# Handover between two expert stages: one head's queries moved behind it, gelu one group later, first gathers reordered

**Trace summary.** The page is one execution under the profiler, slowest core; times in us unless marked ns, Lnnn a source line. Parts: engine busy times, 40 slices in busy tenths (PEclk is TensorE's granted clock), DMA queues, the critical chain, the costliest instruction groups (busy, mean ns, idle before and its releaser), DMA issues.

```text
span 1967.7 us, 18827 instructions
## 1 busy us (share of the span) xinstructions
PE 1666.2 (85%) x5944; PEld 991.4 (50%) x5944; DVE 1226.0 (62%) x3103; ACT 521.3 (26%) x1229; POOL 1040.3 (53%) x1072
## 2 busy tenths in 40 slices
PE   8999979889999997888599999777778777777876
PEld 7789857566566676556244444323233333333332
DVE  1222136686887767667766565866667666776664
ACT  2241211133565103423122222322221222212221
POOL 0000023544443444336577776677777777777773
PEclk9999989989898998988889999899998989999889
DMA  9536456987775788677799999999999999999996
GB/s 388 199 148 257 150 211 255 361 282 267 240 263 187 280 348 296 234 259 253 272 420 420 419 420 420 402 420 419 419 420 420 419 420 419 420 419 420 420 420 246
DMA packets 165843, 656.89 MB, mean 334 GB/s; under 512 B 18672, under 2 KB 18928, under 8 KB 152944
## 3 DMA queue, kind: packets, MB, share of 16 engines
q0 software_dynamic: 147456, 536.94, 70.1%
q1 hardware_dynamic: 17136, 109.31, 14.2%
q10 hardware_dynamic: 1152, 9.44, 1.3%
HBM read 653.51 MB, written 2.10 MB: 333 GB/s over the span
## 4 chain that ended last, share of the span: by engine, by line
DMA 15%; POOL 11%; PE 11%; DVE 11%; issue 5%; ACT 1%; DVEq 0%; POOLq 0%; SPq 0%; ACTq 0%
DMA V<-peer_v_dram,row_no 10%; PE bank L1171 8%; POOL U L724 6%; POOL V L724 5%; DVE U L1750 5%; DMA U<-peer_u_dram,row_no 5%; PE bank L1121 2%; DMA pw<-peer_w_dram 0%; DVE hot L1713 0%; DVE hot L1715 0%; DVE sel L1717 0%; ACT diag L1370 0%; DVE h L1770 0%; DVE hi L1686 0%; DVE sc_rest L1679 0%
## 5 line engine op out<-in xcount | busy, mean ns | idle before, releaser
L1171 PE MATMUL bank<-V,diag 128*128 128x512 f32 x1520 | 732.9, 639 | 178.9 <-DMA V<-peer_v_dram,row_no 177.0
L724 POOL DMA_INDIRECT U<-peer_u_dram,row_no x512 | 524.5, 1024 | 339.4 <-DVE dot L1750 218.8
L724 POOL DMA_INDIRECT V<-peer_v_dram,row_no x512 | 502.3, 981 | 288.2 <-DVE h L1770 141.1
L1171 PEld LDWEIGHTS bank<-V,diag 128*128 128x128 f32 x1520 | 302.9, 204 | 596.5 <-issue 355.1
L1750 DVE CUSTOM_DVE_ANT_0 U<-U,bank 128x1024 f32<-128x1024 f32 x384 | 445.6, 1216 | 143.5 <-DMA U<-peer_u_dram,row_no 143.4
L817 PE MATMUL bank<-hnT,W 128*128 128x128 f32 (+1 forms) x960 | 229.5, 399 | 6.2 <-DMA W<-w_panels_dram 5.4
L817 PEld LDWEIGHTS bank<-hnT,W 128*128 128x128 f32 x960 | 153.3, 201 | 72.7 <-issue 18.5
L1750 DVE CUSTOM_DVE_ANT_0 U<-U,hp 128x1024 f32<-128x1024 f32 x128 | 155.8, 1219 | 22.3 <-DMA U<-peer_u_dram,row_no 22.1
L1770 DVE SCALAR_TENSOR_TENSOR h<-V,wgt,h 128x1024 f32<-128x1024 f32 x128 | 163.7, 1279 | 0.3
L1417 ACT ACTIVATE gel<-dot 128x4 f32<-128x4 f32 x96 | 19.6, 205 | 499.4 <-DVE dot L1750 499.4
L729 POOL COPY row_no<-eidx 128x16 uint32<-128x16 uint32 x32 | 9.3, 290 | 255.1 <-DVE eidx L1720 255.0
(11 more groups left out here) (215 smaller groups left out, 1847.0 us busy)
## 6 DMA issues: line engine op xcount, KB each, us to landing
W<-w_panels_dram SPq DMA_DIRECT2D x84, 1024.0 KB, 7.8
pw<-peer_w_dram SPq DMA_DIRECT2D x8, 1152.0 KB, 8.3
pw<-peer_w_dram ACTq DMA_DIRECT2D x8, 1152.0 KB, 8.7
U<-peer_u_dram,row_no POOLq DMA_INDIRECT x512, 8.0
V<-peer_v_dram,row_no POOLq DMA_INDIRECT x512, 8.1
h<-x_dram SPq DMA_DIRECT2D x7, 512.0 KB, 10.0
gain<-gains_dram SPq DMA_DIRECT2D x7, 512.0 KB, 12.8
out_dram<-hp SPq DMA_DIRECT2D x4, 512.0 KB, 6.3
```

Of the source, the lines that this page charges most:

```text
L724: pool.indirect_dma_start(dst, None, table, bass.IndirectOffsetOnAxis(ap=row_no[:, slot, e:e + 1], axis=0)).then_inc(signal, 16)
L1171: mm = pe.matmul(bank[:, OUT1[i] + n, :], diag1[:, g % 2, j, :], V1[g % VG][:, j, n * 512:(n + 1) * 512], start=(k == 0 and j == 0), stop= ...
```

**Starting point.**

| what | value |
|---|---|
| time, median of 3 runs (lowest to highest) | 1961.87 us (1961.52 to 1964.13) |
| profiled execution: its own time / span | 1969.42 us / 1967.7 us |
| granted TensorE clock, mean | 0.927 |
| busy PE / DVE / POOL / ACT | 1666.2 / 1226.0 / 1040.3 / 521.3 us |
| DMA over the span | 656.89 MB, 334 GB/s |
| chain that ended last, largest parts | DMA 15%, POOL 11%, PE 11%, DVE 11% |

**Reference program.**

```python
def peer_ffn(hn, w_peer_q, sub_keys, peer_u, peer_v):
    q = (hn @ w_peer_q).reshape(B, S, 8, 2, 128)              # 8 heads, two halves
    sc = jnp.einsum('bshpd,hpkd->bshpk', q, sub_keys)         # 128 keys per half
    half_s, half_i = lax.top_k(sc, 16)
    # sums of all 16 x 16 pairs, expert number = i0 * 128 + i1
    best_s, pos = lax.top_k(cand_s, 16)
    gate = softmax(best_s)
    # per token and head, 16 experts:
    a = gelu(einsum('btd,bted->bte', x, peer_u[expert]))
    out = einsum('bte,bted->btd', gate * a, peer_v[expert])   # summed over heads and experts
```

**Patch.**

`EARLY_HEADS` goes from 2 to 1: the second head's queries and scores leave the first stage; TensorE does them at the head of the second stage's first group, and ScalarE copies them after it has copied tile 1's activations and before that group's gelu. ScalarE's gelu of group G in the first stage moves from the middle of group G to the head of group G+1. GpSimd issues the first six rows of `U1` before its last five gathers of the first stage, as soon as the picks of head 0 are there; buffers `V1` change places so that the first V rows need fewer of the first stage's buffers, and the waits are placed finer.

```diff
-EARLY_HEADS = 2
+EARLY_HEADS = 1
...
-        V1 = [at(f"V1_{g}", [P, GE, D], 88.25 + 16 * g) for g in range(VG)]
+        V1 = [at(f"V1_{g}", [P, GE, D], kb) for g, kb in enumerate((104.25, 120.25, 88.25))]
...  GpSimd
+            picked = next((G + 2, n + 1) for G in range(ALL0) for n in range(4) if ("t1", 0) in BESIDE_DVE[G][n])
+            first_rows = [(g, j) for g in range(AHEAD) for j in range(GE)]
+
+            def rows_in_free_place(now):
+                if now == (picked[0] + picked[1] // 4, picked[1] % 4):
+                    for _ in range(GE + 2):
+                        u_row(*first_rows.pop(0))
...
+                        rows_in_free_place((G, 2 * j))
                         at_least(pool, dots0_done, GE0 * (G - UG0) + j + 1)
                         gather(U0[G % UG0][:, j, :], peer_u, N1 + hd % 2, k * GE0 + j, u0_loaded[G % UG0])
...
+                        rows_in_free_place((G, 2 * j + 1))
                         at_least(pool, row0_added, GE0 * (G - 1 - VG0) + j + 1)
                         gather(V0[:, (G - 1) % VG0, j, :], peer_v, N1 + hd % 2, k * GE0 + j, v0_loaded[(G - 1) % VG0])
...
-            for g in range(AHEAD):
-                for j in range(GE):
-                    if g == 1 and j == 2:
-
-                        pool.wait_ge(dots0_done, (ALL0 - 1) * GE0)
-                    u_row(g, j)
-            pool.wait_ge(dots0_done, ALL0 * GE0)
-            pool.wait_ge(row0_added, ALL0 * GE0)
+            for g, j in first_rows:
+                if (g, j) == (1, 2):
+
+                    pool.wait_ge(dots0_done, (ALL0 - 1) * GE0)
+                u_row(g, j)
             for g in range(NGRP):
                 for j in range(GE):
                     v_row(g, j)
+                    if (g, j) == (0, 0):
+                        pool.wait_ge(dots0_done, ALL0 * GE0)
+                    if (g, j) == (0, 2):
+
+                        pool.wait_ge(row0_added, ALL0 * GE0)
                     if g + AHEAD < NGRP:
                         u_row(g + AHEAD, j)
...  TensorE
             for g in range(NGRP - 1):
                 b, k = divmod(g, NG)
-                hd = b + EARLY_HEADS
+                if g == 0:
+
+                    for p in range(2):
+                        project1(EARLY_HEADS, p)
+                    for part in range(2):
+                        scores1(EARLY_HEADS, part)
+                hd = b + EARLY_HEADS + 1
...  ScalarE
+            def gelus0(G):
+                e = G % NG0 * GE0
+                act.wait_ge(dots0_done, (G + 1) * GE0)
+                act.activation(gel[:, e:e + GE0], dot[:, e:e + GE0], ACT.Gelu).then_inc(gelu0_done, 1)
+
             for G in range(ALL0):
                 hd, k = divmod(G, NG0)
-                e = k * GE0
+                if G:
+                    gelus0(G - 1)
                 if hd + 1 < PH and k == TOPK_AT + 2:
                     soft(hd + 1)
                 beside(BESIDE[G][0])
                 beside(BESIDE[G][1])
-                act.wait_ge(dots0_done, (G + 1) * GE0)
-                act.activation(gel[:, e:e + GE0], dot[:, e:e + GE0], ACT.Gelu).then_inc(gelu0_done, 1)
                 beside(BESIDE[G][2])
...
                 beside(BESIDE[G][3])
+
+            gelus0(ALL0 - 1)
...
             copy_hp1(0)
+            for p in range(2):
+                copy_query1(EARLY_HEADS, p)
+            for part in range(2):
+                copy_scores1(EARLY_HEADS, part)
             for g in range(NGRP):
...
-                hd = b + EARLY_HEADS
+                hd = b + EARLY_HEADS + 1
```

More of the change, by code:

```diff
@@ L730, in take_picks @@
                 stand(pool, picks_taken, q + 1)
[L733 to L749, removed]
             def u_row(g, j):
@@ L766, in v_row @@
                 gather(V1[g % VG][:, j, :], peer_v, b % N1, k * GE + j, v1_loaded[g % VG])
-            for g in range(AHEAD):
-                for j in range(GE):
-                    if g == 1 and j == 2:
-                        pool.wait_ge(dots0_done, (ALL0 - 1) * GE0)
-                    u_row(g, j)
-            pool.wait_ge(dots0_done, ALL0 * GE0)
-            pool.wait_ge(row0_added, ALL0 * GE0)
+            picked = next((G + 2, n + 1) for G in range(ALL0) for n in range(4) if ("t1", 0) in BESIDE_DVE[G][n])
[4 more added lines that the diff above has]
+                        u_row(*first_rows.pop(0))
+            for G in range(ALL0 + 1):
+                if G < ALL0 and G % NG0 == 0:
+                    hd = G // NG0
+                    at_least(pool, row0_added, (hd - 1) * TOPK)
+                    take_picks(hd, N1 + hd % 2)
+                for j in range(GE0):
+                    if G < ALL0:
+                        hd, k = divmod(G, NG0)
+                        rows_in_free_place((G, 2 * j))
+                        at_least(pool, dots0_done, GE0 * (G - UG0) + j + 1)
+                        gather(U0[G % UG0][:, j, :], peer_u, N1 + hd % 2, k * GE0 + j, u0_loaded[G % UG0])
+                    if G:
+                        hd, k = divmod(G - 1, NG0)
+                        rows_in_free_place((G, 2 * j + 1))
+                        at_least(pool, row0_added, GE0 * (G - 1 - VG0) + j + 1)
+                        gather(V0[:, (G - 1) % VG0, j, :], peer_v, N1 + hd % 2, k * GE0 + j, v0_loaded[(G - 1) % VG0])
+            for g, j in first_rows:
+                if (g, j) == (1, 2):
+                    pool.wait_ge(dots0_done, (ALL0 - 1) * GE0)
+                u_row(g, j)
             for g in range(NGRP):
```

**After the run.** The kernel needs nearly the same time, 0.40% more.

The changed kernel takes 1972.5 us (median of 6 runs, 1968.8 to 1973.7) against 1963.9 us (1961.5 to 1967.4, 6 runs) for the kernel before: 1.0040 times the time before, 95% interval 1.0028 to 1.0052. It is slower by 0.4%, some 8 us, where about 4 us (0.2%) faster was forecast.

A forecast was written before the change was run, and what follows sets the result against it. The second expert stage was taken as bound by row gathers filling the DMA engines. A net 1 to 3 us at the handover and 1 to 2 us from the gelu made about 4 us: 1958 us, range 1951 to 1965.

The forecast's parts named there:

- The step that failed: First stage: gelu at the head of the next group frees ScalarE from waits such as 7.9 us; gain 1 to 2 us.
- The bound: Second expert stage: bound by its row gathers, DMA share 1.02 and 418 GB/s for 400 us, bytes unchanged.
- The early rows: Handover: six rows issued from about 946.8 us supply the queue 1.3 us sooner and fill 3.5 us of gaps; up to 5 us.
- What is given back: Handover: second head's later picks (near 988 us) and first mixing matmul (8 us later) leave 1 to 3 us net.
- The way to the other side: Second stage's start: later picks and mixing hold buffers, gathers run dry some 8 us, time 1966 us; slower given 0.18.

**Why the prediction was wrong.**

The cause of the loss is the move of ScalarE's gelu in the first stage. Alone in the kernel before it makes it slower by 0.53% (0.36 to 0.70%; 1974.3 against 1965.2 us); with it put back, the changed kernel takes 1964.6 against 1965.2 us, no difference that can be measured.

**The step that failed** is the one on the gelu: moved to the head of the next group, it was to free ScalarE from waits for dot products and to gain 1 to 2 us. It rested on one wait of ScalarE near 762 us, 7.9 us long, ahead of a norm's square. That wait only changed its cause: with the gelu moved, the square waits 4.8 us for its own input from VectorE, and VectorE is 6.5 us late against the kernel before both at 742 and at 770 us. Where the move acts is the stretch from about 478 to 570 us, where the attention of tiles 1 to 3 passes from TensorE to VectorE to ScalarE and back, with the row work in between. VectorE is busy there for 67.8 of 80.1 us and TensorE for 76.1. In five kernels of which none moves the gelus of this stretch, the work between the same two VectorE instructions takes 80.05 to 80.11 us. With them moved it takes 92.0 us with the gelu moved everywhere (the changed kernel and the move alone), 88.8 us (groups 16 to 27 alone, or 0 to 27) and 83.2 us (from group 16 on). Of TensorE's 11.9 us more, 5.5 are idle time (9.5 for 4.0 us), most of it waiting for VectorE's maxima of the scores (4.7 for 1.3 us), and 6.4 are the same matmuls taking longer: the clock stood at half, 1.2 of 2.4 GHz, for 37.5 us of this stretch where it did for 20.5, a mean of 0.80 for 0.87. Sixteen matmuls that took 5.33 us at the full clock took 7.68.

The two longest waits for the maxima, 1.8 and 2.9 us, held nobody up in themselves: TensorE had come early, and VectorE kept its place through both. What cost time came behind them. Between two instructions of VectorE where TensorE never stood still, the work took 15.9 us for 10.6, since the clock was at half for part of it (0.73 for 1.00 in the mean). With the gelu moved from group 16 on, the same program kept the full clock there and took 11.6 us, and the whole stretch 83.2 us. So 8.8 of the 11.9 us came only where TensorE's clock was at half for longer. That the waits brought it down is read from the traces and was not tested.

The Trainium skill, page "TensorE: Matmul & The Clock Gate", section "What's actually happening", says that the clock has two levels, chosen by how busy TensorE has been of late. The trace agrees on the levels: all granted clocks in it are 0.5 or 1.0. On the cause it agrees in part: with the gelu moved, 1.8 us of waiting end just before the fall at 500.3 us, and 1.4 us of standing still lie before that at 531.0 us, but 8.2 us of idle time in the stretch of another kernel brought no more time at half clock.

It isn't the number of ScalarE's table loads: 15 in this stretch with and without the move, 146 for 143 in the whole kernel. Nor can a gain be seen ahead of the stretch. The instruction at which the stretch begins comes at 474.2 to 481.4 us without moves before group 16, and at 477.3 to 480.6 us with them. ScalarE's waits for dot products are 168 us from 340 to 955 us in the kernel before, but few of them held anybody up: over that time VectorE waited 15.4 us for ScalarE and TensorE 8.7. In the changed kernel it is 16.4 and 3.3 us, and 3.8 of the 16.4 are for the moved gelu, for which VectorE never waited before.

**Open.** Why the early moves and those in the stretch are both needed. That the early ones bring TensorE early into the stretch does not look like the reason: in the one recorded execution of each, it begins at 477.4 us with groups 16 to 27 moved alone and at 478.5 us with groups 0 to 27, and takes 88.8 us in both. Groups 16 to 27 alone cost 0.15% (0.01 to 0.28%), all the others 0.06% (-0.04 to 0.16%), groups 0 to 27 together 0.53% (0.35 to 0.71%). The ten runs with groups 16 to 27 alone lie between 1961.7 and 1973.5 us, the four with every group's gelu moved and nothing else within 2.0 us of each other, so it looks as if the early moves turn a loss that comes in some runs into one that comes in all. That wasn't tested. The same page and section of the Trainium skill says of a kernel's start that the number of matmuls at the lower clock varies from run to run of one kernel. The mean granted clocks of the ten runs, 0.925 to 0.934, don't contradict it and don't show it either, for the stretch itself is recorded in one run of each kernel.

**The bound**, that gathers fill the DMA engines through the second stage, held: the stage is bound by its gathers, with a DMA share of 1.02 and 418 GB/s from 1100 to 1500 us in the changed kernel as before.

**The early rows**, six gathers of the second stage issued as soon as head 0's experts are picked and forecast to gain up to 5 us, held: with GpSimd's new order alone the kernel is faster by 0.17% (0.05 to 0.28%), 3.8 us by the medians, and the DMA engines are 66% busy from 945 to 960 us where they were 53%. From head 0's picks to the end it takes 1016.5 us, where kernels with the old order take 1018.6 to 1019.9 us (1021.5 in the long profiled execution of the kernel before).

**What is given back** was 2 to 4 us of the 5 by the forecast. It is 3.2 us by the medians (1964.6 against 1961.4 us) and 5.5 by the ratios, and it came about otherwise. The forecast was that the second head's queries, moved behind the last gelu, bring that head's picks 42 us after head 0's, and the first mixing matmul 8 us later. In the changed kernel it is 42.8 us (995.2 - 952.4), and the first mixing matmul comes 51.0 us after head 0's picks (1003.4) for 39.9, 11 us later. But with the second head moved alone its picks come 34.9 us after head 0's, sooner than the 39.4 us of the kernel before, the first mixing matmul 41.5 us, and the move costs nothing (0.02%, -0.13 to 0.17%). What brings the picks late is the second head together with the six early rows (41.1 us with the gelu put back; 40.8 us with the gathers reordered alone). These rows stand ahead of the first stage's last rows and move the last gelu from 14.5 to 21.2 us after head 0's picks. This the forecast left out. With the second head moved too, whose copies stand behind that gelu in ScalarE's order, none of the 3.8 us of the reordered gathers is left (0.11% slower than before, -0.04 to 0.26%). So the 42 us was right in part by luck.

**The way to the other side** that the prediction named, gathers that run dry for 8 us at the stage's start, is not what happened. The time from head 0's picks to the end is 1019.6 us in the changed kernel and 1019.0 us in the kernel with the gelu moved alone, which has the old handover.

**What to carry to other kernels.**

A wait of an engine off the critical path isn't worth removing for itself. Where several engines pass work round with little slack (here 76.1 and 67.8 of 80.1 us busy), moving one small instruction changes who meets whom; cost it in that stretch and not from one wait elsewhere, and look at TensorE's clock beside the waits themselves. Measure the parts of a combined change one by one: of the three here one gained 0.17%, one did nothing alone and took that gain away in company, and one lost 0.53%.

**What the runs showed of the hardware.**

A few microseconds of idle time of TensorE came with a larger loss: 5.5 us more of it with 17 us more at half clock (37.5 for 20.5) and 6.4 us more of busy time. The link is not one to one. With the gelu moved from group 16 on, 8.2 us of idle time came with the 20.5 us at half clock of the kernel before, and the same program took 83.2 us in place of 92.0.

A switch of ScalarE's function table cost 1.3 us here. The Trainium skill, page "ScalarE: Activation LUTs", section "What ACT_TABLE_LOAD costs", gives 1283 ns for the load and 1380 ns for draining, 2.66 us in all. In the changed kernel's timeline the load takes the 1.28 us, but it starts when the activation before it ends, and the gelu follows at once. The same holds, with less than 0.1 us on either side, for 103 of the kernel's 146 loads. The measurement decides:

```profile
542.89 0.49 ACT L1333 ACTIVATE sg<-bank 128x384 f32<-128x384 f32 x1 [6.98 <-PE bank L831]
543.40 1.28 ACT L1410 ACT_TABLE_LOAD   x1
544.69 0.20 ACT L1410 ACTIVATE gel<-dot 128x2 f32<-128x2 f32 x1
544.91 1.28 ACT L1268 ACT_TABLE_LOAD   x1
```
